# Transposing the first expert chunk's rows half by half, with its four banks copied out by two engines

## The chip, the cores and the metric

The kernel runs on one core of one Trainium2 chip. The metric is the device time of one execution in microseconds. The engines go by the profile's names: PE (TensorE's matmuls; PEld are its weight loads), DVE (VectorE), ACT (ScalarE), POOL (GpSimd) and SP (SyncE); a name with a q at its end (PEldq, ACTq) is that engine's sequencer, which reads the instructions in their order.

## What is computed

One layer of a streaming encoder for 2048 new frames and 8 x 16 running ones (2176 rows of 1024 numbers, all f32): a mixer with two kinds of heads, then a mixture of experts, then a norm. Only the mixture matters here. Each row picks one of 4 groups and then 2 of its 8 experts; every expert is a gated MLP with three 2 MB weight matrices.

```python
def expert_ffn(xb, wg, wu, wd):
    return (jax.nn.silu(xb @ wg) * (xb @ wu)) @ wd

def hier_moe(x, ...):
    grp = jnp.argmax(g_logits, axis=-1)                  # 1 of 4 groups
    top_v, top_i = lax.top_k(e_in, TOP_K_INNER)          # 2 of its 8 experts
    gates = p_grp * jax.nn.softmax(top_v, axis=-1)
    # rows are sorted by expert, run through expert_ffn, and summed per row by gate
    y = jax.ops.segment_sum(y_sorted * g_sorted[:, None], tok_sorted, num_segments=N)
```

## The kernel before

**Mixer.** A loop over groups of 256 rows computes both mixers, norms the rows for the mixture, stores them to `h2_rows` in HBM, routes them, and scatters a (row number, gate) pair to `slot_table` in HBM, each expert having slots of its own.

**Plan.** When the last group is routed, DVE works out from the counts per expert a list of chunks (`plan`, a row of integers: expert, first slot, and where each chunk size ends). A chunk is up to 180 rows of one expert; there are five sizes, 180 first. PE moves two diagonals onto one partition by matmuls into bank `ps0` (L999), and DVE copies them out to `plan` (L1580), which frees the bank.

**First chunk's rows.** Meanwhile POOL reads the first chunk's 180 row numbers (`load_index_at`, tile `idx_in`) and calls `gather` (L696): two indirect DMAs, one for each half of 90 rows, each 90 x 4 KB, into `xg` (the profile calls the tile `ri`, since it is laid over that one). Both add 16 to one semaphore, `xg_loaded`.

**Pre stage.** PE waits for both halves, and `columns("pre", 0, 0, CH)` (L1010) transposes them, 16 transposes of 90 rows by 128 columns into the banks `xT0` to `xT3`, which are `ps0` to `ps3` here. `xT0` stands in the bank that the plan leaves. ACT copies the four banks out to `xTm` (`x_columns`, L1171; the profile calls all tiles of this stage `w_out_sb`).

**Size loads.** Behind that, each of PE, ACT and DVE reads five chunk bounds out of `plan` into registers (`size_ends`, L380), since they are the bounds of its loops over chunks. On PE and ACT these loads stand behind the pre stage in program order, on DVE behind the copy of the plan. PE then waits for the copy of `xT3` and goes into the loop.

**Chunk loop.** For each chunk PE runs the gate and up matrices (L1025, four banks of 2 x 8 matmuls of 128 x 128 weights), transposes the next chunk's rows (L1010 again), runs the down matrix (L1037), and transposes the results back (L1046). ACT takes silu of the gate half (L1184), DVE multiplies it by the up half (L1611). Between its second and third multiplication of a chunk, DVE's program has `add_rows`: it waits for the rows of sums that the chunk before must be added to (`part`, the profile's `gate_sb`; fetched by POOL at L735 with row numbers from `idx_out`), makes their store indices (L1588), and adds two halves (L1595). The first chunk has this step too, on rows that stand for nothing.

**POOL's order** around it: `gather` of chunk 0, two register loads of the plan, a wait for `xg_loaded` at 32, then `load_index(1)` (L692, the row numbers of chunk 1), `gather` of chunk 1, two small index DMAs, `idx_out` (L692), then `fetch_rows` (L735). SP, once the plan is out, loads expert 1's three matrices (6 MB).

All of this is raw code: each engine runs its own program in written order, and semaphores are written by hand. `wait_full`, `wait_free` and `wait_out` wait for a bank that is written, free, or copied out.

Of the kernel before, what the change touches and what calls it, by code (L numbers as in the profile page):

```python
# [13 lines left out]
P = 128  # L14
# [19 lines left out]
CH = SIZES[0]  # L34
# [88 lines left out]
def hymba_step(nc, a):  # L123

    with ExitStack() as ctx:  # L125
# [3 lines left out]
        def sem(name):  # L129
            return ctx.enter_context(nc.semaphore(name))  # L130
# [188 lines left out]
        plan_ready = sem("plan_ready")  # L319
        w_loaded = [[sem(f"w_loaded{i}{x}") for x in ("gu", "d")] for i in range(2)]  # L320
        ix_loaded = sem("ix_loaded")
        xg_loaded = sem("xg_loaded")
        sg_ready = sem("sg_ready")
        nx_loaded = sem("nx_loaded")
        none_loaded = sem("none_loaded")
# [32 lines left out]
        def wait_out(eng, seg, it, job):  # L358

            eng.wait_ge(psum_read[JOBS.bank(seg, job)], JOBS.before(seg, it, job) + 1)  # L360

        def full(seg, job):
            return psum_full[JOBS.bank(seg, job)]
# [14 lines left out]
        def size_ends(eng):  # L378

            return [0] + [eng.value_load(plan[0:1, 2 * P + k:2 * P + k + 1], min_val=2 * k + 2, max_val=P - 2)  # L380
                          for k in range(len(SIZES))]
# [213 lines left out]
        def _(pool):  # L595
# [98 lines left out]
            def gather():  # L694
                for h in range(2):
                    pool.indirect_dma_start(xg[:, h, :], None, h2_rows,  # L696
                                            bass.IndirectOffsetOnAxis(ap=idx_in[:, h, 0:1], axis=0),
                                            bounds_check=NTOK - 1, oob_is_err=False).then_inc(xg_loaded, 16)


            load_index_at(0, idx_in, ix_loaded)
# [17 lines left out]
                pool.wait_ge(moe_carry, n)  # L719
                carry(pool).then_inc(moe_carry, 1)  # L720

            pool.wait_ge(xg_loaded, 32)
            load_index(1, idx_in, ix_loaded)
            pool.wait_ge(ix_loaded, 32)
            wait_full(pool, "pre", 0, "xT3")
# [42 lines left out]
            def finish(q, more):  # L768

                pool.wait_ge(ia_ready, q + 1)  # L770
                for h in range(2):
                    pool.wait_ge(added, 2 * q + 1 + h)
                    carried(7 * q + 1 + h)
                    pool.indirect_dma_start(acc, bass.IndirectOffsetOnAxis(ap=idx_a[:, h, 0:1], axis=0),
                                            ysb[:, h, :], None,
                                            bounds_check=NTOK - 1, oob_is_err=False).then_inc(part_stored, 16)
                if more:
                    pool.wait_ge(xg_loaded, 32 * q + 64)
                    load_index(q + 2, idx_in, ix_loaded)
                roots(q)  # L780

                pool.wait_ge(nx_loaded, 16 * q + 16)
                pool.wait_ge(part_stored, 32 * q + 32)
                carried(7 * q + 4)
                nc.gpsimd.tensor_copy(idx_out[:], idx_nx[:]).then_inc(io_ready, 1)
                pool.wait_ge(io_ready, q + 1)
                carried(7 * q + 5)
                fetch_rows()
                row_numbers(q + 1)

                if more:
                    pool.wait_ge(ix_loaded, 16 * q + 48)
                    wait_full(pool, "chunk", q, "xT3")
                carried(7 * q + 6)
                if more:
                    gather()
                    load_index(q + 1, idx_nx, nx_loaded)
                store_rows(q, 7 * q + 7)
# [5 lines left out]
            carried(7 * chunks + 2)  # L804
            roots(chunks)
            store_rows(chunks, 7 * chunks + 4)
            pool.wait_ge(xg_loaded, 32 * chunks + 32)
            pool.wait_ge(nx_loaded, 16 * chunks)  # L808
            pool.wait_ge(part_stored, 32 * chunks)  # L809
            pool.wait_ge(y_stored, 32 * chunks + 64)  # L810
# [3 lines left out]
        def _(pe):  # L814
# [186 lines left out]

            def columns(seg, q, n, size):

                pe.wait_ge(xg_loaded, 32 * n + 32)
                for j in PAIRS:
                    bank = wait_free(pe, seg, q, f"xT{j}")
                    for k in range(2):
                        for h in range(2):
                            at, n = k * CH + h * HF, max(size // 2, TMIN)
                            mm = pe.transpose(bank[:, at:at + n], xg[0:n, h, (2 * j + k) * P:(2 * j + k + 1) * P],  # L1010
                                              ident[0:n, 0:n])
                    mm.then_inc(full(seg, f"xT{j}"), 1)

            columns("pre", 0, 0, CH)
            wait_out(pe, "plan", 0, "plan")
            ends = size_ends(pe)
            wait_out(pe, "pre", 0, "xT3")

            def chunk(q, i, size):
# [37 lines left out]
        def _(act):  # L1057
# [109 lines left out]
            def x_columns(seg, q, size):  # L1167
                for j in PAIRS:
                    bank = wait_full(act, seg, q, f"xT{j}")
                    both = bank[:, 0:2 * CH].rearrange("p (x n) -> p x n", n=HF)[:, :, 0:size // 2]  # L1170
                    nc.scalar.copy(xTm[:, 2 * j:2 * j + 2].rearrange("p k h n -> p (k h) n")[:, :, 0:size // 2], both)\  # L1171
                        .then_inc(read(seg, f"xT{j}"), 1)
# [19 lines left out]
                        .then_inc(read("chunk", f"r{i}0"), 1)  # L1192

            act.nop().then_inc(ysq_ready, 1)
            x_columns("pre", 0, CH)
            wait_out(act, "plan", 0, "plan")
            ends = size_ends(act)
            for k, size in enumerate(SIZES):
# [6 lines left out]
        def _(dve):  # L1205
# [373 lines left out]
            dve.wait_ge(plan_ready, 1)  # L1579
            V.tensor_copy(plan[0:1, 0:2 * P], bank[0:1, 0:2 * P]).then_inc(read("plan", "plan"), 1)  # L1580
            wait_out(dve, "plan", 0, "plan")
            ends = size_ends(dve)

            def add_rows(n):
# [92 lines left out]
```

## Time and profile before

| what | us |
|---|---|
| time, median of 3 runs | 1716.51 |
| lowest and highest of the 3 | 1713.6, 1717.34 |
| the profiled execution's own time | 1715.8 |
| its span, first to last instruction | 1714.1 |
| mixer, up to about | 803 |
| last routing, plan, first chunk's rows | 803 to 833.75 |
| chunk loop on PE, first matmul to last | 833.75 to about 1691 |
| last stores | to 1714.1 |

The span is what the trace shows; 1.7 us lie around it. Times in the trace count from the span's start. A row of the timeline gives start, length, engine, line, operation, output and inputs, and in square brackets how long the engine had been idle and what released it.

### The profile page before, as it was taken

To read this page: it belongs to the slowest core of one execution; us is meant where nothing else is said; L and a number is where in the kernel's file an instruction comes from. 1 tells how busy PE (TensorE), PEld (TensorE's weight loads), DVE (VectorE), ACT (ScalarE), POOL (GpSimd) and SP (SyncE) were. 2 spreads that over 40 slices of the span, in tenths; PEclk is the share of its full clock that TensorE was granted. 3 is DMA by queue.
4 is the path that set the end of the run, shared out by engine and by line. 5 is a ranking of instruction groups with operands and counts; after the bars stand their busy time and mean duration, and the time that the engine had idled before them with its cause. 6 is when DMAs were issued, how large, how long until landed. Compare 5 with 4: busy or idle time off the path is not lost. (4 is left out here: it accounts for less than half of the span.)

```text
span 1714.1 us, 29999 instructions
## 1 busy us (share of the span) xinstructions
PE 1653.9 (96%) x10522; PEld 1419.0 (83%) x10522; DVE 816.9 (48%) x2079; ACT 411.6 (24%) x867; POOL 599.2 (35%) x950
## 2 busy tenths in 40 slices
PE   7999999999999999997699999999999999999994
PEld 5867676767667686865699999999999999999994
DVE  3548666666666575666332333333333334333433
ACT  2413141313223141313122121221212222222221
POOL 1141111111111011111354454545556555555663
PEclk9999999999999999999799999999999999999997
DMA  9523705142242406075688798989999999999961
GB/s 296 175 74 123 237 8 193 52 138 106 98 147 72 173 21 213 1 209 164 209 271 264 236 306 273 303 271 306 296 304 319 311 310 330 322 312 314 328 221 43
DMA packets 168196, 357.81 MB, mean 209 GB/s; under 512 B 40246, under 2 KB 43223, under 8 KB 165208
## 3 DMA queue, kind: packets, MB, share of 16 engines
q1 hardware_dynamic: 135544, 303.11, 53.3%
q0 software_dynamic: 32608, 54.10, 11.2%
q8 instruction: 30, 0.49, 0.1%
q14 instruction: 14, 0.11, 0.0%
HBM read 330.18 MB, written 70.37 MB: 234 GB/s over the span
## 5 line engine op out<-in xcount | busy, mean ns | idle before, releaser
L374 POOL TENSOR_TENSOR pad<-mhalf 128x1 f32<-128x1 f32 x296 | 115.1, 389 | 916.7 <-DVE slot L1505 225.2
L1025 PE MATMUL ps<-w_out_sb,w_in_sb 128*128 128x156 f32 (+4 forms) x3072 | 395.6, 286 | 1.3 <-ACT w_out_sb L1171 1.3
L1025 PEld LDWEIGHTS ps<-w_out_sb,w_in_sb 128*128 128x128 f32 x3072 | 387.4, 190 | 1.6 <-issue 1.6
L836 PE MATMUL ps<-cols_sb,w_in_sb 128*128 128x256 f32 (+1 forms) x1728 | 360.8, 369 | 0.7 <-ACT cols_sb L1081 0.7
L836 PEld LDWEIGHTS ps<-cols_sb,w_in_sb 128*128 128x128 f32 x1728 | 313.9, 191 | 44.0 <-issue 3.8
L1611 DVE TENSOR_TENSOR w_out_sb<-ps,w_out_sb 128x128 f32<-128x128 f32 (+4 forms) x128 | 39.4, 309 | 376.4 <-ACT w_out_sb L1184 376.4
L1184 ACT ACTIVATE w_out_sb<-ps 128x128 f32<-128x128 f32 (+4 forms) x128 | 37.3, 292 | 470.0 <-PE ps L1025 470.0
L1025 PE MATMUL ps<-w_out_sb,rows_sb 128*128 128x156 f32 (+4 forms) x1024 | 136.9, 285 | 0.0
L1037 PE MATMUL ps<-w_out_sb,w_in_sb 128*128 128x156 f32 (+4 forms) x1024 | 130.6, 288 | 0.8 <-DVE w_out_sb L1611 0.8
L1025 PEld LDWEIGHTS ps<-w_out_sb,rows_sb 128*128 128x128 f32 x1024 | 130.7, 189 | 0.0
L1037 PE MATMUL ps<-w_out_sb,cols_sb 128*128 128x156 f32 (+4 forms) x1024 | 129.9, 288 | 0.0
L1037 PEld LDWEIGHTS ps<-w_out_sb,w_in_sb 128*128 128x128 f32 x1024 | 127.3, 190 | 1.1 <-issue 1.0
L1037 PEld LDWEIGHTS ps<-w_out_sb,cols_sb 128*128 128x128 f32 x1024 | 127.4, 191 | 0.0
L919 PE MATMUL ps<-w_out_sb,cols_sb 128*128 128x512 f32 x280 | 122.5, 592 | 0.0
L860 PE MATMUL ps<-w_in_sb,cols_sb 128*128 128x512 f32 x272 | 119.9, 594 | 0.0
L1617 DVE COPY w_out_sb<-ps 128x256 f32<-128x256 f32 (+4 forms) x128 | 56.5, 453 | 132.7 <-PE ps L1037 132.7
L919 PEld LDWEIGHTS ps<-w_out_sb,cols_sb 128*128 128x128 f32 x280 | 52.7, 190 | 63.6 <-issue 63.6
L860 PEld LDWEIGHTS ps<-w_in_sb,cols_sb 128*128 128x128 f32 x272 | 50.5, 190 | 57.4 <-issue 57.4
L735 POOL DMA_INDIRECT gate_sb<-acc_rows,idx_out x66 | 86.2, 1305 | 30.5 <-issue 21.9
L1191 ACT COPY w_out_sb<-ps 78x512 f32<-78x512 f32 (+4 forms) x64 | 37.2, 581 | 193.5 <-PE ps L1046 193.5
L1074 ACT ACTIVATE h2T<-rows_sb 128x1024 f32<-128x1024 f32 x33 | 34.8, 1054 | 198.4 <-DVE rows_sb L1402 171.5
L1595 DVE SCALAR_TENSOR_TENSOR w_out_sb<-w_out_sb,idx_out,gate_sb 90x1024 f32<-90x1024 f32 x66 | 81.7, 1278 | 0.7
(236 smaller groups left out, 1983.8 us busy)
## 6 DMA issues: line engine op xcount, KB each, us to landing
w_in_sb<-in_w_gate SPq DMA_DIRECT2D x32, 2048.0 KB, 8.9
w_in_sb<-in_w_up SPq DMA_DIRECT2D x16, 2048.0 KB, 20.0
w_in_sb<-in_w_down SPq DMA_DIRECT2D x16, 2048.0 KB, 20.2
rows_sb<-in_w_up SPq DMA_DIRECT2D x16, 2048.0 KB
cols_sb<-in_w_down SPq DMA_DIRECT2D x16, 2048.0 KB
w_out_sb<-in_w_out SPq DMA_DIRECT2D x28, 1024.0 KB, 6.5
w_out_sb<-w_mixed SPq DMA_DIRECT2D x20, 1024.0 KB, 5.9
rows_sb<-in_x SPq DMA_DIRECT2D x34, 512.0 KB, 4.0
```

What stands on the lines that cost most here:

```text
L374: return eng.tensor_tensor(pad[:, n:n + 1], mhalf[:, 0:1], mhalf[:, 0:1], ALU.mult)
L735: pool.indirect_dma_start(part[:, h, :], None, acc, bass.IndirectOffsetOnAxis(ap=idx_out[:, h, 0:1], axis=0), bounds_check=NTOK - 1, oob_i ...
L836: mm = pe.matmul(bank[:, cc * n:(cc + 1) * n], w_in_v[:, k, col:col + P], hT[:, k, 0:n], start=(k == 0), stop=(k == KD - 1))
L860: mm = pe.matmul(bank[:, :], hT[:, k, t * P:(t + 1) * P], w_in_v[:, k, DA:2 * DA], start=(k == 0), stop=(k == KD - 1))
L919: mm = pe.matmul(bank[:, :], lhs[:, k, :], w_q[s][:, k, :], start=(k == 0), stop=(k == 3))
L1025: mm = pe.matmul(bank[:, m * CH:m * CH + size], w[:, k, f * P:(f + 1) * P], xTm[:, k, :, 0:size // 2], start=(k == 0), stop=(k == KD - 1))
L1037: mm = pe.matmul(bank[:, k * CH:k * CH + size], wd_e[i][:, f, d:d + P], hTm[:, f, 0:size], start=(f == 0), stop=(f == KE - 1))
L1184: nc.scalar.activation(sg[:, f, 0:size], bank[:, 0:size], ACT.Silu).then_inc(sg_ready, 1)
L1191: nc.scalar.copy(ysb[0:size // 2, 0, i * BANK:(i + 1) * BANK], bank[0:size // 2, :])\
L1595: V.scalar_tensor_tensor(out=ysb[:, h, 0:D], in0=ysb[:, h, 0:D], scalar=idx_out[:, h, 1:2].bitcast(F32), in1=part[:, h, 0:D], op0=ALU.mult ...
L1611: V.tensor_tensor(hTm[:, f, 0:size], bank[:, CH:CH + size], sg[:, f, 0:size], ALU.mult)\
L1617: V.tensor_copy(yT[:, 2 * j:2 * j + 2, 0:size], pair(bank, size)).then_inc(read("chunk", f"y{j}"), 1)
```

## The change

The semaphore of the gathered rows becomes two, one for each half. Every wait on it becomes two waits: on PE and POOL in the pre stage, and once for each chunk in the loops.

For the first chunk, PE runs `first_columns` in place of `columns`. It waits for half 0 and transposes that half's 8 pieces over the four banks, then waits for half 1 and does the other 8; each bank is told full after its second half. PE's wait ahead of the loop is for the copies of both `xT2` and `xT3`.

ACT copies out banks `xT0` and `xT2`, and DVE `xT1` and `xT3`. DVE's two copies stand behind its copy of the plan and ahead of its size loads.

```diff
-        xg_loaded = sem("xg_loaded")
+        xg_loaded = [sem(f"xg_loaded{h}") for h in range(2)]
...
-                                            bounds_check=NTOK - 1, oob_is_err=False).then_inc(xg_loaded, 16)
+                                            bounds_check=NTOK - 1, oob_is_err=False).then_inc(xg_loaded[h], 16)
...
-            pool.wait_ge(xg_loaded, 32)
+            for h in range(2):
+                pool.wait_ge(xg_loaded[h], 16)
             load_index(1, idx_in, ix_loaded)
...
-                    pool.wait_ge(xg_loaded, 32 * q + 64)
+                    for h in range(2):
+                        pool.wait_ge(xg_loaded[h], 16 * q + 32)
...
-                pe.wait_ge(xg_loaded, 32 * n + 32)
+                for h in range(2):
+                    pe.wait_ge(xg_loaded[h], 16 * n + 16)
...
-            columns("pre", 0, 0, CH)
+            def first_columns():
+
+                for h in range(2):
+                    pe.wait_ge(xg_loaded[h], 16)
+                    for j in PAIRS:
+                        bank = ps[JOBS.bank("pre", f"xT{j}")] if h else wait_free(pe, "pre", 0, f"xT{j}")
+                        for k in range(2):
+                            at = k * CH + h * HF
+                            mm = pe.transpose(bank[:, at:at + HF], xg[0:HF, h, (2 * j + k) * P:(2 * j + k + 1) * P],
+                                              ident[0:HF, 0:HF])
+                        if h:
+                            mm.then_inc(full("pre", f"xT{j}"), 1)
+
+            first_columns()
             wait_out(pe, "plan", 0, "plan")
             ends = size_ends(pe)
+            wait_out(pe, "pre", 0, "xT2")
             wait_out(pe, "pre", 0, "xT3")
...
-            x_columns("pre", 0, CH)
+            for j in (0, 2):
+                bank = wait_full(act, "pre", 0, f"xT{j}")
+                nc.scalar.copy(xTm[:, 2 * j:2 * j + 2].rearrange("p k h n -> p (k h n)"), bank[:, 0:2 * CH])\
+                    .then_inc(read("pre", f"xT{j}"), 1)
...
             wait_out(dve, "plan", 0, "plan")
+            for j in (1, 3):
+                bank = wait_full(dve, "pre", 0, f"xT{j}")
+                V.tensor_copy(xTm[:, 2 * j:2 * j + 2].rearrange("p k h n -> p (k h n)"), bank[:, 0:2 * CH])\
+                    .then_inc(read("pre", f"xT{j}"), 1)
             ends = size_ends(dve)
```

The order of PE's instructions behind the plan's matmuls, before (`ident,ri` are the transposes, `TENSOR_LOAD plan` with its two `ISA` a size load, `psum_read` tells that a bank is copied out):

```order
L1010 MATMUL ps0<-ident,ri 128x90 [waits psum_read0,xg_loaded]
L1010 MATMUL ps0<-ident,ri 128x90 x3
L1010 MATMUL ps1<-ident,ri 128x90 [waits psum_read1]
L1010 MATMUL ps1<-ident,ri 128x90 x3
L1010 MATMUL ps2<-ident,ri 128x90 [waits psum_read2]
L1010 MATMUL ps2<-ident,ri 128x90 x3
L1010 MATMUL ps3<-ident,ri 128x90 [waits psum_read3]
L1010 MATMUL ps3<-ident,ri 128x90 x3
L380 TENSOR_LOAD plan [waits psum_read0]
L380 ISA x2
```

And of the change, at the same place, from the last bank's first half on (the first halves of `ps0` to `ps2` stand ahead in the same way, and the very first waits for `psum_read0,xg_loaded0`):

```order
L1026 MATMUL ps3<-ident,ri 128x90 [waits psum_read3]
L1026 MATMUL ps3<-ident,ri 128x90
L1026 MATMUL ps0<-ident,ri 128x90 [waits xg_loaded1]
L1026 MATMUL ps0<-ident,ri 128x90
L1026 MATMUL ps1<-ident,ri 128x90 x2
L1026 MATMUL ps2<-ident,ri 128x90 x2
L1026 MATMUL ps3<-ident,ri 128x90 x2
L380 TENSOR_LOAD plan [waits psum_read0]
L380 ISA x2
```

The wait for the second half now stands in the middle of the transposes; the size loads stand behind all 16 as before.

On DVE, behind the plan's diagonals, before:

```order
L1578 CAST plan<-pairs 1x6 [waits psum_full0]
L1580 CAST plan<-ps0 1x256 [waits plan_ready]
L380 TENSOR_LOAD plan [waits psum_read0]
L380 ISA x2
L380 TENSOR_LOAD plan
```

And of the change:

```order
L1599 CAST plan<-pairs 1x6 [waits psum_full0]
L1601 CAST plan<-ps0 1x256 [waits plan_ready]
L1605 COPY w_out_sb<-ps1 128x360 [waits psum_full1,psum_read0]
L1605 COPY w_out_sb<-ps3 128x360 [waits psum_full3]
L380 TENSOR_LOAD plan
L380 ISA x2
```

The two copies have moved in ahead of DVE's five size loads, which now come behind the transposes.

## Rows read from the trace of the kernel before

**Rows 1.** PE's waits from 800 to 860 us: waiting line and releaser, total, times, longest.

```profile
PE ps L1025 <- ACT w_out_sb L1171: 1.3, 1, 1.3
PE ps L1037 <- DVE w_out_sb L1611: 0.8, 1, 0.8
```

**Rows 2.** Busy time of each engine by stretch, granted clock, DMA share, GB/s.

```profile
824.00:826.00 2.00, 0.00 (x0) 0.00 (x0) 1.72 (x10) 0.00 (x0) 1.69 (x2) 0.50 0.26 45
826.00:827.00 1.00, 0.01 (x1) 0.04 (x1) 0.77 (x4) 0.00 (x0) 0.13 (x1) 0.50 0.68 258
827.00:828.00 1.00, 1.00 (x4) 0.88 (x4) 0.00 (x0) 0.00 (x0) 0.00 (x0) 0.50 0.72 143
828.00:829.00 1.00, 0.18 (x1) 0.00 (x0) 0.57 (x2) 0.00 (x0) 0.00 (x0) 0.50 0.61 213
833.75:839.50 5.75, 5.75 (x19) 5.75 (x20) 0.00 (x0) 1.28 (x1) 0.82 (x1) 0.50 1.04 392
...
858.00:1691.00 833.00, 831.39 (x7024) 829.74 (x7024) 300.39 (x537) 184.75 (x445) 454.48 (x698) 1.00 0.90 289
```

**Rows 3.** Timeline of the pre stage, all engines: start, length, engine, line, operation.

```profile
826.99 1.19 PE L999 MATMUL ps<-diag,ones 128*128 128x128 f32 x4 [13.04 <-DVE diag L1576]
...
828.41 0.41 DVE L1580 CAST plan<-ps 1x256 int32<-1x256 f32 x1
...
829.77 2.66 PE L1010 MATMUL ps<-ident,ri 90*128 90x90 f32 x16 [1.59 <-DMA ri<-h_rows,idx_in]
...
830.66 2.26 ACT L1171 COPY w_out_sb<-ps 128x360 f32<-128x360 f32 x4 [16.63 <-PE ps L1010]
...
831.48 0.59 POOL L692 DMA_DIRECT2D idx_in<-slot_table  x1 [5.35 <-ACT w_out_sb L1171]
...
833.75 2.30 PEld L1025 LDWEIGHTS ps<-w_out_sb,w_in_sb 128*128 128x128 f32 x8 [1.59 <-issue]
```

**Rows 4.** Size loads, line 380: count, length min/median/max in ns, first and last start.

```profile
L380 DVEq TENSOR_LOAD <-plan x5: 299/316/557, 828.9 to 832.0; - x5
...
L380 PEldq TENSOR_LOAD <-plan x5: 295/311/492, 829.8 to 832.8; - x5
...
L380 PEldq SEQ_ASSERT  x5: 18/18/28, 830.6 to 833.4; - x5
L380 ACTq TENSOR_LOAD <-plan x5: 275/280/478, 832.5 to 834.8; - x5
```

**Rows 5.** Timeline of chunk 0 up to its down matrix.

```profile
838.68 1.03 POOL L696 DMA_INDIRECT ri<-h_rows,idx_in  x1 [6.61 <-DMA idx_in<-slot_table]
...
842.10 0.35 DVE L1611 TENSOR_TENSOR w_out_sb<-ps,w_out_sb 128x180 f32<-128x180 f32 x1 [9.32 <-ACT w_out_sb L1184]
...
851.29 1.07 POOL L735 DMA_INDIRECT gate_sb<-acc_rows,idx_out  x1 [8.58 <-DMA idx_out<-slot_table]
...
854.92 0.16 DVE L1588 SCALAR_TENSOR_TENSOR idx_a<-gate_sb,tok 90x2 uint32<-90x2 f32 x1 [7.59 <-DMA gate_sb<-acc_rows,idx_out]
...
855.18 2.48 DVE L1595 SCALAR_TENSOR_TENSOR w_out_sb<-w_out_sb,idx_out,gate_sb 90x1024 f32<-90x1024 f32 x2
...
856.19 1.41 PE L1010 MATMUL ps<-ident,ri 90*128 90x90 f32 x16
...
856.63 1.08 POOL L374 TENSOR_TENSOR pad<-mhalf 128x1 f32<-128x1 f32 x1 [2.42 <-DVE w_out_sb L1595]
...
857.58 0.59 DVE L1611 TENSOR_TENSOR w_out_sb<-ps,w_out_sb 128x180 f32<-128x180 f32 x2
...
858.39 0.87 PE L1037 MATMUL ps<-w_out_sb,w_in_sb 128*128 128x180 f32 x4 [0.80 <-DVE w_out_sb L1611]
```

**Rows 6.** DVE's copies of a 128x360 bank in the chunk loop: busy us, mean ns.

```profile
L1617 DVE COPY w_out_sb<-ps 128x360 f32<-128x360 f32 x16 | 8.5, 530 | 24.7 <-PE ps L1037 24.7
```

**Rows 7.** Single instructions on POOL and its sequencer: ns min/median/max, first and last start.

```profile
L374 POOL TENSOR_TENSOR pad<-mhalf x296: 184/198/1194, 5.6 to 1701.1; 128x1 f32<-128x1 f32 x148
...
L692 POOLq MOVE idx_in<-slot_table x2: 29/29/29, 830.9 to 859.2; - x2
```

More of the change, by code:

```diff
@@ L806, in _ @@
             store_rows(chunks, 7 * chunks + 4)
-            pool.wait_ge(xg_loaded, 32 * chunks + 32)
+            for h in range(2):
+                pool.wait_ge(xg_loaded[h], 16 * chunks + 16)
             pool.wait_ge(nx_loaded, 16 * chunks)
@@ L1012, in columns @@
                     mm.then_inc(full(seg, f"xT{j}"), 1)
-            columns("pre", 0, 0, CH)
+            def first_columns():
+                for h in range(2):
+                    pe.wait_ge(xg_loaded[h], 16)
[8 more added lines that the diff above has]
+            first_columns()
             wait_out(pe, "plan", 0, "plan")
             ends = size_ends(pe)
+            wait_out(pe, "pre", 0, "xT2")
             wait_out(pe, "pre", 0, "xT3")
```

## The prediction

> **What bounds the kernel now.** I read the stages first. In the chunk loop PE is busy for 831.39 of 833.00 us [rows 2], so whatever delays or hastens PE there goes to the end one for one, unless PE waits for something with a clock of its own. The second view is therefore the list of PE's waits from the last routing through chunk 0 [rows 1]. Two matter: 1.3 us ahead of the chunk loop's first matmul (L1025), and 0.8 us ahead of chunk 0's down matrix (L1037). The change works on the first, and the question is what ends each last. The third view is the timeline of the two places [rows 3, 5], with the sequencers' register loads beside it [rows 4], since a wait put down to ACT may really be PE's own queue.
>
> **The pre stage as it runs.** PE's 16 transposes begin at 829.77, when both halves have landed, and end at 832.43 (829.77 + 2.66). ACT's four copies end at 832.92 (830.66 + 2.26). The chunk's first matmul comes at 833.75 [rows 3], 0.83 us after the copy that the profile names as its releaser. The handover from the plan's copy-out is not shown to be that slow, so something else is late: PE's five size loads. They are issued from 829.8 to 832.8, and the last one's bounds test is issued at 833.4 [rows 4], after the copy's end. From there it is 0.35 us to the first matmul, with the branch into the loop between, and PEld's row indeed calls its idle time "issue" [rows 3]. So **the size loads, not the transposes or the copies, set the start of chunk 0**: 829.8 plus 3.6 us plus 0.35 us.
>
> **When the loads begin.** PE's first load is issued at 829.8, just as the transposes' wait for the gather ends, though the plan that it reads has been ready since 828.82 (828.41 + 0.41) [rows 3, 4]. ACT shows the same: its first load is issued at 832.5, where its fourth copy starts (832.92 less a quarter of the four copies, about 0.5, gives 832.4), and not before [rows 3, 4]. In both rows the sequencer passed engine instructions that were ready but unfinished, and did not pass one that still waited for a semaphore.
>
> **The change part by part.**
>
> *Transposes of half 0, moved ahead.* The traffic of the gathers is 45 GB/s for 2 us, then 258, 143 and 213 for 1 us each [rows 2]: 90 + 258 + 143 + 213 KB, about 704 KB of 2 x 369 KB (90 rows of 4 KB each). Half 0's 369 KB have moved by about 827.1 if the halves go in order. The last bytes move just before 829.0 and PE starts at 829.77, so 0.8 us from last byte to start; half 0 would be usable at about 827.9. It isn't the last condition: bank `ps0` is free only at 828.82, when the plan is copied out [rows 3]. With 0.1 us for the handover, transposes start at about 828.95 in place of 829.77, 0.82 us earlier. If the halves interleave instead, the bound is 829.77 and nothing moves. Eight transposes take 1.33 us (half of 2.66), to 830.3, when half 1 has been there since 829.77; the other eight end at about 831.6 in place of 832.43.
>
> *Copies on two engines.* Banks now become full every 0.33 us (two transposes) in place of 0.66. ACT's copy takes at most 0.57 us (2.26 / 4) and DVE's 0.53 us [rows 6]. The last one, `xT3` on DVE, would run from about 831.7 to 832.25, 0.7 us earlier than now.
>
> *Size loads, the same five, behind the transposes.* Between them and the half that comes last stands the wait for half 1, over at 829.77 as now. So PE's first load is issued at 829.8 again, the last test at 833.4, and L1025 starts at 833.75 again: **0 us**. The bounds: if the sequencer passes the waiting transposes, loads start at 829.0 and end at 832.6, behind the copy's 832.25, and L1025 starts at 832.95: 0.8 us gained. If the interleaved transposes hold up a load, some tenths are lost. I take 0, by the two rows of PE and ACT.
>
> The Trainium skill's page "Advanced Engine Details and Errata", section "Sequencer Loop", speaks for the other bound: an engine instruction is pushed into its queue and waits for semaphores there, while the sequencer reads on to control instructions. By that rule the loads would pass the waiting half and the start would come 0.8 us earlier. This trace doesn't agree, with 829.8 and 832.5 as the first loads' times on PE and ACT; the second bound stays as a rival.
>
> *What an earlier start would bring.* Chunk 0's next wait is L1037 at 858.39. Its releaser is DVE's third and fourth multiplications, at 857.58 + 0.59, and these stand behind `add_rows` in DVE's program: the two adds of 2.48 us from 855.18, which wait for the fetch that POOL issued at 851.29, when `idx_out` had landed [rows 5]. That chain starts at POOL's L692 at 831.48 [rows 3] and goes over the row numbers' landing (838.68), a gather and `idx_out`; it waits for both halves and the plan, as now, and never for PE's transposes or the copies. PE's own work ends at 857.60 (856.19 + 1.41). So PE, if 0.8 us early, waits 1.6 us in place of 0.8, and starts L1037 at 858.39 again. A late start is covered in the same way, up to 0.8 us. This is the second cover, and it stands even if the first falls.
>
> *DVE's size loads, later.* They are issued from 828.9 to 832.0 now [rows 4]; behind the copies they start at about 831.7 and end some 3.6 us later, at 835.3. DVE's next work for PE is at 842.10 [rows 5]: 6.8 us of cover. ACT's loads start about 1 us earlier; nothing waits for them.
>
> *Two waits in place of one*, on PE and POOL, for each of 33 chunks. The nearest row for a small sequencer step is 29 ns on POOL [rows 7]: at most 33 x 0.029 = 1.0 us if none were hidden. PE loses 1.6 us in all of the loop's 833 [rows 2] although its queue already holds such steps, so I take 0.
>
> *DVE's two copies beside POOL.* They fall at about 831.1 to 832.25, when POOL issues L692 (831.48, 0.59 us). One row shows POOL held while DVE works: L374 took 1.08 us at 856.63, beside DVE's L1595, against a median of 0.198 [rows 5, 7]. At that row's size, 0.9 us at most, it would delay the chain that ends at L1037. L1595 reads two tiles of SBUF, the copies read a PSUM bank, so I take 0.
>
> The Trainium skill's page "SBUF — State Buffer", section "Who interferes with whom", has copies among the DVE operations that can lock GpSimd out; the page "VectorE: DVE Perf Modes", section "Mode 2×_2P", needs the source in SBUF for it. No run here shows the two together; by the first alone the sum would be +0.5 us, by both 0.
>
> **Sum.** 0 at L1025, 0 at L1037, 0 in the loop. The profiled execution would be 1715.8 again, 0.7 under the median of its three runs; I forecast the median, **1716.5 us**.
>
> **Rivals.**
>
> - *The whole gain arrives.* The sequencer passes the second half's wait (0.8 us at L1025), and the fetch's landing comes early enough in that execution that L1037 doesn't absorb it. For it: landings vary. Against it: the chain would have to be over 1.6 us earlier than in this trace, with nothing in the change that hastens it. Time: 1716.5 - 0.8 = 1715.7. With the granted clock still at 0.50 (1.2 GHz) until 839.50 [rows 2], half of this is lost if the clock rises at the same time as now.
> - *POOL is held by DVE's copies* (slower). Place: L692 at 831.48. Price: 0.5 us for a copy's length, 0.9 at the held row's size, passed on through `idx_out`, the fetch and `add_rows` to L1037, where PE has no slack in that direction. It decides as soon as a copy overlaps L692. Time: 1717.0 to 1717.4.
> - *The change doesn't do what it says*: the halves interleave, and half 0 is usable no earlier than half 1. Then transposes stay at 829.77; DVE's copies still help by some tenths ahead of a start that they don't set. Time: 1716.5.
>
> **How the numbers follow.** Forecast 0.78, whole gain 0.09, POOL held 0.06, halves interleaved 0.05, something that no row shows 0.02. A measurement of this kernel can tell about 0.2% (3.4 us) from no change, and none of these reaches that. The three runs of before lie 2.9 under to 0.8 over their median, so a new median may scatter by a good 1 us either way, more below than above. The range goes from the whole gain less 1.7 (1714.0) to POOL held plus 0.8 (1718.0). Chances: within 0.2% 0.92, and 0.04 on either side, left to scatter and to what no row shows.
>
> **What would show it.** In the profile after: transposes in two groups or one from about 828.95, ending near 831.6; ACT and DVE with two copies each; PE's size loads still from 829.8 to 832.8, and L1025 still at 833.75 or within 0.2 us of it, counted from the second half's landing; L1037 still released by DVE's L1611 with a wait of about 0.8 us, and at the same distance from POOL's fetch. Wrong would be: loads issued at 829.0; L1037 without a wait; L692 on POOL longer than 0.6 us; a loop that is longer than 833 us by about 1 us, which would be the doubled waits; or a gain over 1 us, for which I have no mechanism.

## Result: about 2.5 us slower, lost in the chunk loop and not where the change was made

Timed in turns with the kernel before: 1717.43 us (median of 22 runs) against 1714.74 (22 runs), a ratio of **1.0014, 95% interval 1.0008 to 1.0020**, or some 2.4 us (the two medians lie 2.7 us apart). A second set of the unaltered changed kernel gave 1.0021 (1.0012 to 1.0030). The profiled execution of the changed kernel has a span of 1715.0 us; its plan was copied out 2.2 us sooner than in the profiled execution of before, ahead of anything that the change touches, so times below are counted from a common event.

**The pre stage.** Timeline of the changed kernel, all engines (start, length, engine, line, operation, count, idle time before and its releaser):

```profile
826.23 0.41 DVE L1601 CAST plan<-ps 1x256 int32<-1x256 f32 x1
...
826.79 2.63 PE L1026 MATMUL ps<-ident,ri 90*128 90x90 f32 x16 [0.79 <-DVE plan L1601]
...
828.56 1.06 ACT L1215 COPY w_out_sb<-ps 128x360 f32<-128x360 f32 x2 [16.69 <-PE ps L1026]
...
828.93 1.06 DVE L1605 COPY w_out_sb<-ps 128x360 f32<-128x360 f32 x2 [2.29 <-PE ps L1026]
829.36 0.59 POOL L692 DMA_DIRECT2D idx_in<-slot_table  x1 [5.42 <-ACT w_out_sb L1215]
...
831.90 2.46 PE L1043 MATMUL ps<-w_out_sb,w_in_sb 128*128 128x180 f32 x7 [2.47 <-issue]
```

Counted from the plan's copy-out, the transposes start 0.56 us behind it (826.79 - 826.23) where they started 1.36 behind it [rows 3]: the 0.8 us are there. The first matmul of chunk 0 comes 5.67 us behind it (831.90 - 826.23), where it came 5.34 behind [rows 3]: nothing of the gain arrives. The 0.3 us that it comes later isn't the change's: the second half landed 1.57 us behind the copy-out here (827.80) and 1.31 behind it before (829.72). Counted from that landing, the first matmul comes 4.10 us later in this trace and 4.03 in the trace of before; in E2 and G1 below, which have the new first chunk too, it is 4.13 and 4.09. Its idle time is "issue", as before. The size loads of PE's sequencer (count, ns min/median/max, first and last start):

```profile
L380 PEldq TENSOR_LOAD <-plan x5: 307/308/498, 827.9 to 830.8; - x5
...
L380 PEldq SEQ_ASSERT  x5: 18/18/28, 828.6 to 831.4; - x5
```

The first load is issued at 827.9; the second half's last landing signal is at 827.80 in the trace. Chunk 0's down matrix, from the timeline:

```profile
855.55 0.59 DVE L1636 TENSOR_TENSOR w_out_sb<-ps,w_out_sb 128x180 f32<-128x180 f32 x2
...
856.36 1.94 PE L1055 MATMUL ps<-w_out_sb,w_in_sb 128*128 128x180 f32 x11 [0.54 <-DVE w_out_sb L1636]
```

It is still released by DVE's third and fourth multiplications, 30.13 us behind the copy-out against 29.98 before [rows 3, 5]. So by the start of chunk 0's down matrix the change is worth nothing and costs no more than 0.2 us.

**The chunk loop.** Stretches of before (first fence) and of after (second): us, then busy us and count of PE, PEld, DVE, ACT and POOL, granted clock, DMA share, GB/s.

```profile
858.00:1691.00 833.00, 831.39 (x7024) 829.74 (x7024) 300.39 (x537) 184.75 (x445) 454.48 (x698) 1.00 0.90 289
1387.00:1485.00 98.00, 98.00 (x898) 97.81 (x897) 37.23 (x68) 22.48 (x56) 56.99 (x88) 1.00 0.99 319
1484.00:1536.00 52.00, 51.78 (x484) 51.59 (x483) 18.90 (x35) 12.64 (x32) 29.15 (x46) 1.00 0.98 319
```

```profile
858.00:1691.00 833.00, 830.18 (x7015) 828.16 (x7014) 299.44 (x536) 182.77 (x441) 451.33 (x695) 1.00 0.90 288
1387.00:1485.00 98.00, 96.70 (x878) 96.31 (x876) 37.32 (x68) 21.80 (x55) 54.72 (x88) 1.00 1.00 318
1484.00:1536.00 52.00, 49.85 (x464) 49.61 (x464) 18.84 (x35) 13.07 (x32) 28.89 (x45) 1.00 0.96 322
```

In the two short stretches, where the rows of chunks 20 to 26 are transposed, PE is busy 1.3 and 1.9 us less; in the rest of the loop it is not less busy than before. There the DMA engines are nearly as full as PE (a share of 0.96 to 1.00 in the two traces), though the mean over the loop is 0.90 in both. PE's waits behind chunk 0, of before and then of after (total us, times, longest):

```profile
PE ps L1010 <- DMA ri<-h_rows,idx_in: 0.2, 1, 0.2
```

```profile
PE ps L1014 <- DMA ri<-h_rows,idx_in: 2.5, 3, 1.1
```

PE waits for gathered rows ahead of a chunk's transposes. Of these waits, the one that both traces of the changed kernel show at over 1 us is chunk 26's, and it starts on POOL. POOL's timeline in the pass that asks for chunk 26's rows, before and after:

```profile
1520.80 0.19 POOL L374 TENSOR_TENSOR pad<-mhalf 128x1 f32<-128x1 f32 x1
1521.59 1.01 POOL L696 DMA_INDIRECT ri<-h_rows,idx_in  x1 [0.60 <-issue]
1525.09 1.01 POOL L696 DMA_INDIRECT ri<-h_rows,idx_in  x1 [2.48 <-issue]
```

```profile
1520.33 0.19 POOL L374 TENSOR_TENSOR pad<-mhalf 128x1 f32<-128x1 f32 x1
1524.02 1.01 POOL L696 DMA_INDIRECT ri<-h_rows,idx_in  x1 [3.49 <-issue]
1525.34 1.01 POOL L696 DMA_INDIRECT ri<-h_rows,idx_in  x1 [0.30 <-issue]
```

POOL's sequencer stops once in this pass, and no wait accounts for it ("issue"): from one of its register instructions to the next it takes 3.5 us, where 0.58 us is usual at that place, so what follows is some 2.9 us late. (The texts below call this the stop of 3.25 us, counted from the last start or end on POOL's engine.) Before, the stop stood between the two halves of the gather (3.50 us from one to the other, where 1.3 is usual, as in the last two lines); now it stands ahead of the first half (3.69 us behind L374, where it was 0.79). And PE, before and after:

```profile
1534.26 1.17 PE L1010 MATMUL ps<-ident,ri 66*128 66x66 f32 x16
```

```profile
1535.02 1.22 PE L1014 MATMUL ps<-ident,ri 66*128 66x66 f32 x16 [1.03 <-DMA ri<-h_rows,idx_in]
```

### The profile page after: what moved, and what is told of

Read it like the earlier page. It is cut to its first block and busy times, and to the rows that moved or that the text cites. A ratio compares the mean times of both kernels' runs of the same rounds, so it can differ in the third digit from the quotient of the medians.

```text
span 1715.0 us, 30065 instructions
## 1 busy us (share of the span) xinstructions
PE 1652.3 (96%) x10522; PEld 1419.1 (83%) x10522; DVE 817.5 (48%) x2081; ACT 410.3 (24%) x865; POOL 598.4 (35%) x950
## 5 line engine op out<-in xcount | busy, mean ns | idle before, releaser
L374 POOL TENSOR_TENSOR pad<-mhalf 128x1 f32<-128x1 f32 x296 | 115.2, 389 | 920.7 <-DVE slot L1526 225.2
L1043 PE MATMUL ps<-w_out_sb,w_in_sb 128*128 128x156 f32 (+4 forms) x3072 | 395.8, 287 | 2.5 <-issue 2.5
L1043 PEld LDWEIGHTS ps<-w_out_sb,w_in_sb 128*128 128x128 f32 x3072 | 387.5, 190 | 2.7 <-issue 2.7
L1043 PE MATMUL ps<-w_out_sb,rows_sb 128*128 128x156 f32 (+4 forms) x1024 | 136.9, 286 | 0.0
L1043 PEld LDWEIGHTS ps<-w_out_sb,rows_sb 128*128 128x128 f32 x1024 | 130.8, 189 | 0.0
```

Source lines behind the costliest of these rows:

```text
L374: return eng.tensor_tensor(pad[:, n:n + 1], mhalf[:, 0:1], mhalf[:, 0:1], ALU.mult)
L1043: mm = pe.matmul(bank[:, m * CH:m * CH + size], w[:, k, f * P:(f + 1) * P], xTm[:, k, :, 0:size // 2], start=(k == 0), stop=(k == KD - 1))
```

## Experiments

Three theories. **W**: the doubled waits in the loop cost time by themselves (theory A in most of the texts below; B is POOL's part of it). **C**: the first chunk's new order costs it. **P**, formed after the first four runs: the place of POOL's stop. All kernels keep the whole computation.

### Which part of the change (E1, E2)

E1 takes the changed kernel's two semaphores with the first chunk as it was; E2 the reverse.

```diff
 E1 (against the changed kernel)
-            first_columns()
+            columns("pre", 0, 0, CH)
 ...
-            for j in (0, 2):                      # ScalarE's two copies; VectorE's two are gone too
+            x_columns("pre", 0, CH)
 E2 (against the changed kernel)
-                for h in range(2):
-                    pe.wait_ge(xg_loaded[h], 16 * n + 16)
+                pe.wait_ge(xg_loaded, 32 * n)     # in the loop; the first gather has two of its own
```

> The changed kernel with the first chunk put back as it was: its transposes start when both halves are there, and ScalarE copies all four banks. What stays of the change is the pair of landing semaphores, and with it two waits in place of one on PE and on POOL in each of the 33 passes of the loop. The whole computation is kept. Theory A (the doubled waits in the loop cost the time, PE's above all): slower than before by 2 to 3 us, all of it in chunks 19 to 30, where the trace of after loses 0.30, 0.37, 0.90 and 1.20 us at the transposes of chunks 20, 22, 24 and 26. Theory C (the first chunk's new order costs it, by what it moves of the phase of everything behind it): within 0.5 us of before.

> The complement: the first chunk is transposed half by half and copied out by two engines as in the changed kernel, with a pair of semaphores of its own; the gathers in the loop signal one semaphore, and PE and POOL wait once in a pass, as before. The whole computation is kept. Theory A: within 0.5 us of before. Theory C: slower by 2 to 3 us. By my prediction of the first chunk alone: 0 us, since the next matmuls start when the size loads let them.

E1: 1717.36, ratio **1.0016 (1.0007 to 1.0025)**. E2: 1715.66, ratio **1.0005 (0.9996 to 1.0014)**; before 1715.04. So the pair of semaphores in the loop brings the loss without the new first chunk. The times alone leave C a part, since E2's interval reaches up to 1.0014; the traces leave it none behind chunk 0 (E2's chunks 18 to 32 take 342.28 us, before's 342.03, E1's 345.71). In E1's trace chunks 20 to 24 lose next to nothing; the loss comes at chunk 26, with a wait of 2.07 us, and at chunk 27, with 1.7 us at a lower clock (below). E2's trace has the stop between the halves, as before.

### Is it the number of waits (E3, E4, E7, F3, G3)

One semaphore, as before, but more waits on it in each pass (the five edits in one sketch; M and K are 1 where a run isn't named).

```diff
-                pe.wait_ge(xg_loaded, 32 * n + 32)
+                for _ in range(K if seg == "chunk" else 1):    # E3, F3: 2; E7: 4; G3: 6
+                    pe.wait_ge(xg_loaded, 32 * n + 32)
-                    pool.wait_ge(xg_loaded, 32 * q + 64)
+                    for _ in range(M):                         # E4, F3: 2; G3: 6
+                        pool.wait_ge(xg_loaded, 32 * q + 64)
```

> The kernel before, with PE alone waiting twice for the landed rows in each pass of the loop (the same semaphore, the same value, so the second wait is always met). The whole computation is kept. Theory A, with PE as its place: slower by 2 to 3 us, with a landing-to-start time of about 0.23 us in place of 0.12 us in the chunks that wait for their gather. Theory B (POOL's added wait, or the place of POOL's code, costs the time): within 0.5 us of before. A sum that simply adds 33 times the 0.105 us of a blocked start would give 3.5 us; only the chunks that wait for their gather pay, so some 10 of them would give about 1 us.

> The kernel before, with POOL alone waiting twice for the landed rows in each pass of the loop, PE once. The whole computation is kept. Theory A, with PE as its place: within 0.5 us of before. Theory B (POOL's chain: store, wait, next index load, next gather, each put off by the added wait): slower by 2 to 3 us, with each gather of chunks 20 to 30 issued later by some tenths of a us.

> The kernel before, with PE waiting four times for the landed rows in each pass of the loop (three of them always met at once). The whole computation is kept. It measures the price of a further wait: if each adds 0.105 us to a blocked start, the landing-to-start time is about 0.12 + 3 x 0.105 = 0.44 us in the chunks that wait for their gather, and with 2 to 4 such chunks the whole is slower by 1 to 2 us than before; had all 32 chunks to pay, it would be 10 us. If met waits cost nothing, before's time within 0.5 us.

> The kernel before, with one semaphore, but PE and POOL both wait twice on it in each pass of the loop: the sum of E3 and E4. The whole computation is kept. If the waits' own price is what is left beside the stop, 0.5 to 1.5 us slower than before, with the stop between the halves of chunk 26's gather. If doubled waits on both engines make up the whole loss (E1: 2.3 us), 2 to 3 us slower, and then it is not the pair of semaphores. If waits cost nothing that can be measured: before's time.

> The kernel before, one semaphore, with PE and POOL both waiting six times on it in each pass of the loop, five of them met at once. The whole computation is kept. If F3's 1.6 us were the price of one added wait on each engine, five of them cost 5 to 8 us. If the added waits are met while the engine waits for something else anyway, before's time within 1 us. Landing to PE start in the chunks that wait: 0.12 + 5 x 0.05 to 0.105 us, 0.4 to 0.65 us.

| run | waits on PE / POOL | ratio to before | landing to PE start, blocked |
|---|---|---|---|
| E3 | 2 / 1 | 1.0007 (0.9998 to 1.0016) | 0.23 us |
| E4 | 1 / 2 | 1.0004 (0.9995 to 1.0013) | 0.12 us |
| E7 | 4 / 1 | 1.0001 (0.9992 to 1.0010) | 0.33 us |
| F3 | 2 / 2 | 1.0010 (1.0001 to 1.0019) | 0.23 us |
| G3 | 6 / 6 | 1.0002 (0.9993 to 1.0011) | 0.44 us |

A further wait does put off a blocked start, by 0.1 us for the second and some 0.05 for each one more (landing signal to first transpose, read from the traces). But only the one to three chunks that are blocked pay, and six waits on both engines give before's time. F3 alone leaves 1 out, barely; with five times its added waits G3 doesn't, so W falls as the cause of the whole loss (G3's interval still allows it 1.9 us; the traces below allow it less). In all five traces the stop stands between the halves of chunk 26's gather.

### Where POOL's stop stands (E5, E6, F1, F2, G1, G2)

I tried to move it by adding DMAs ahead of the loop: plain loads (E5: one, on before; E6: seven, on the changed kernel), and gathers of 8 bytes a row (F1: one, on before; F2 and G1: seven, on the changed kernel; G2: seven, on before). The edits are put together in one sketch; K is the number of added DMAs, and they stand in different places ahead of the loop.

```diff
+            for i in range(K):                                         # E5, E6: this load alone
+                load_index_at(0, spare[:, 2 * i:2 * i + 2, :], spare_loaded)
+                pool.indirect_dma_start(spare[:, i, :], None, table,   # F1, F2, G1, G2
+                                        bass.IndirectOffsetOnAxis(ap=spare_ix[:, 0, 0:1], axis=0),
+                                        bounds_check=NE * SLOTS - 1, oob_is_err=False).then_inc(spare_loaded, 16)
```

> The kernel before with one more small load on POOL's DMA queue (an index list into a spare tile, after the first chunk's gathers, read by nobody). The whole computation is kept. In the traces so far POOL's sequencer stops for 3.25 us at its 173rd DMA and again 119 or 120 DMAs later, in chunk 14 and in chunk 26: between the two halves of chunk 26's gather in before, E2, E3 and E4, but ahead of its first half in after and E1. Theory P (the place of that stop is what costs the time): the added load moves the stop by one DMA, ahead of the first half in chunk 26, PE then waits 1 to 2 us there, and the whole is slower by 1.2 to 2.2 us than before. If the stop doesn't go by the count of DMAs it stays where it is, and the time is that of before, within 0.5 us. Theory A (the waits themselves): no change.

> The changed kernel with seven more small loads on POOL's DMA queue in the same place, so that the stop, if it goes by the count of DMAs, falls on the stores of the final rows, behind the gathers. The whole computation is kept. Theory P: of the 2.4 us lost, 1.2 to 2.2 come back, so 1715.3 to 1716.2 where before is 1715.0, and PE's wait at chunk 26 falls from about 1.0 us to 0.3 us or less. Theory A: slower than before by 2 to 3 us still.

> The kernel before with one added gather by an index list (8 bytes a row into a spare tile, read by nobody) on POOL ahead of the fetch of chunk 0's partial rows. The whole computation is kept. E5 and E6 showed that plain loads don't move POOL's stop of 3.25 us; in all runs so far 141 such gathers and scatters precede its first place, and 237 (236 in after, E1, E6) its second. Theory P (the place of the stop costs the time, and it goes by this count): both stops come one DMA earlier, ahead of the first half of the gathers of chunks 14 and 26; PE then waits 1 to 2 us at chunk 26, and the loop from chunk 1 to chunk 32 is 1 to 2 us longer than before's 823.7; the whole 1 to 2 us slower. If the stop doesn't go by this count, it stays where it is, and the time is that of before.

> The changed kernel with seven such added gathers by an index list, so that the stops, if they go by this count, fall between the halves of the gather one pass earlier (chunk 25) and on the store of final rows. The whole computation is kept. Theory P: of the 2.5 us of loss 1 to 2 come back; PE's wait at chunk 26 is under 0.3 us. The added gathers stand near chunk 0's fetch and may cost up to 1 us there. Otherwise: chunk 26 still waits 1 us or more, and the loss stays.

> The changed kernel once more, unaltered, beside the runs above on the same chip: a second trace of it. Expected 2.4 us slower than before (1 to 3.4); the stop again ahead of the first half in chunk 26, with PE waiting 1 us or more there, if its place belongs to this program; between the halves, if the place is chance.

> The changed kernel with seven added gathers of 8 bytes a row on POOL, three behind the first chunk's gather and four ahead of chunk 0's fetch, where POOL waits. The whole computation is kept. Theory P (the place of the stop): as in F2 the stop comes behind the gathers of chunks 14 and 26, PE's wait at chunk 26 is under 0.4 us, the stretch from chunk 18 to chunk 32 takes 341.9 to 343.3 us as in the kernels without the loss (344.5 to 345.7 in those with it), and the time is that of G2 within 0.7 us. Theory W (the doubled waits): 2 us slower than G2, with the loss still in chunks 20 to 26.

> The kernel before with the same seven added gathers in the same places: the control for G1. The whole computation is kept. If the added gathers cost nothing by themselves: before's time within 1 us, with 341.9 to 343.3 us from chunk 18 to chunk 32 if the stop is not ahead of a gather. If the stop lands ahead of the first half of chunk 26's gather here, 1.2 to 2.2 us slower, which would be theory P shown without the change.

The unaltered changed kernel, run again beside F1 and F2, gave 1718.71 (before's runs beside it 1713.94) and the ratio of 1.0021 quoted above, with the stop ahead of the first half again. E5 came out at 1.0002 (0.9993 to 1.0011), E6 at 1.0011 (1.0002 to 1.0020), G1 at 1.0009 (1.0000 to 1.0018), G2 at 1.0000 (0.9991 to 1.0009).

Moving the stop on purpose failed in E5, E6, F1, G1 and G2: the stop stood where it stands without the added DMAs, so it goes neither by the count of DMAs nor by that of gathers. In F2 it moved, behind both halves of the gather and the row numbers' load, to the first scatter of results (L766):

```profile
1532.39 1.02 POOL L699 DMA_INDIRECT ri<-h_rows,idx_in  x1 [0.60 <-issue]
1533.71 1.01 POOL L699 DMA_INDIRECT ri<-h_rows,idx_in  x1 [0.30 <-issue]
1534.74 0.61 POOL L695 DMA_DIRECT2D idx_nx<-slot_table  x1
...
1537.97 1.00 POOL L766 DMA_INDIRECT out_y<-gate_sb,idx_y  x1 [2.39 <-issue]
```

That is the trace that tells most: the changed kernel, two semaphores and all, without the stop ahead of chunk 26's rows. Its chunks 18 to 32 take 341.94 us, before's 342.03. (Its own time, 1.0070, is no measure: from chunk 1's transposes to chunk 2's it takes 10.3 us longer than the changed kernel, 43.4 against 33.1, which its added gathers bring. F1 is 2.9 us longer there than before, 36.3 against 33.4, at 1.0022.) Worked out from the starts of the transposes in every trace, in us; the middle columns count from the start of chunk 25's transposes:

```
kernel          chunks   gather 26: issued  its rows  PE comes  PE late,   PE late,
                18-32    half 0    half 1   landed    by itself chunk 26   chunks 19-25
before          342.03   11.64     15.14    24.06     24.31     0.00       0.52
E2              342.28   11.73     15.22    24.46     24.31     0.27       0.51
E3              342.98   11.64     15.13    24.48     24.31     0.39       1.00
E4              342.42   11.73     15.22    24.13     24.31     0.00       0.56
E5              343.22   11.87     15.36    24.51     24.31     0.32       1.38
E7              342.26   11.63     15.12    24.20     24.31     0.22       0.53
F1              343.78   11.64     15.14    24.60     24.31     0.41       1.83
F3              342.14   10.88     14.37    23.54     24.31     0.00       0.65
G2              341.43   11.75     15.24    23.97     24.34     0.00       0.04
G3              342.55   11.64     15.13    24.26     24.31     0.38       0.64
F2              341.94   11.75     13.07    23.50     24.31     0.00       0.53
after           344.87   14.51     15.82    25.28     24.31     1.19       2.08
after, again    344.49   14.52     15.85    25.69     24.31     1.61       0.82
E1              345.71   14.51     15.83    26.31     24.31     2.23       0.32
E6              345.52   14.51     15.83    25.56     24.34     1.44       2.55
G1              344.77   14.63     15.95    25.76     24.31     1.68       0.00
```

Chunks 2 to 18 take 448.31 to 448.41 us in all sixteen. Behind them there are two kinds. With the stop ahead of the first half, rows land 25.3 to 26.3 us behind chunk 25's start, and PE is 1.2 to 2.2 us late; in all others they land at 23.5 to 24.6, and PE is at most 0.4 late. The two kinds don't overlap in the first column: 344.5 to 345.7 against 341.4 to 343.8, a mean of 345.1 against 342.5. Only part of the lateness is the late issue itself: with the stop ahead, the second half goes out at 15.8 to 16.0 in place of 14.4 to 15.4 (F2 aside), some 0.7 us later, and then takes 9.5 to 10.5 us to land, in place of 8.7 to 9.5. In F2, whose halves also go out 1.3 us apart and not 3.5, it takes 10.4 us. So in these traces the rows land later behind a second half that follows the first closely than behind one held up by the stop. The timed ratios go with the kinds: 1.0014, 1.0021, 1.0016 (E1), 1.0011 and 1.0009 with the stop ahead; 1.0000 to 1.0010 (F3) without, F1 and F2 left aside. The two lots touch, so the times support the division into kinds but don't prove it.

G1 against G2 is the change alone, both with the same added gathers: 344.77 against 341.43 in the traces, with the stop ahead in one and between in the other. Their timed medians are only 1.1 us apart (1717.95 and 1716.83), and their intervals overlap (1.0000 to 1.0018, 0.9991 to 1.0009). G1's profiled execution was also its slowest, at 1721.33, so the 3.3 us of the traces may be more than its usual loss. Behind G1's wait the granted clock was also lower. Stretches of G1 ahead of chunk 26 and behind its transposes' start:

```profile
1528.00:1537.00 9.00, 8.55 (x77) 8.36 (x75) 3.30 (x7) 0.97 (x4) 6.92 (x9) 1.00 0.92 280
1538.00:1543.00 5.00, 4.93 (x36) 4.94 (x37) 0.37 (x2) 2.21 (x6) 1.71 (x4) 0.66 1.03 376
```

The granted clock fell from 1.00 (2.4 GHz) to a mean of 0.66, that is, to 0.5 (1.2 GHz) for part of the stretch, after an idle time of 1.52 us; in E1 it did so after 2.07 us. Chunks 26 to 32 took 147.3 us in these two, 145.6 to 146.1 in the rest. In the three other traces with the stop ahead, with idle times at chunk 26 of 1.03 us (after), 1.28 (E6) and 1.45 (after, again), it didn't fall.

In G1 the second half of the first chunk's rows landed late, which sets the two halves of its transposes apart. PE's rows, and the loads of its sequencer:

```profile
831.10 1.46 PE L1041 MATMUL ps<-ident,ri 90*128 90x90 f32 x8 [3.06 <-DMA ri<-h_rows,idx_in]
833.75 1.46 PE L1041 MATMUL ps<-ident,ri 90*128 90x90 f32 x8 [1.18 <-DMA ri<-h_rows,idx_in]
837.79 0.96 PE L1058 MATMUL ps<-w_out_sb,w_in_sb 128*128 128x180 f32 x2 [2.58 <-issue]
```

```profile
L383 PEldq TENSOR_LOAD <-plan x5: 301/311/492, 833.8 to 836.6; - x5
```

The loads begin with the second eight transposes, 2.7 us behind the first eight.

### The gather ahead of the fetch (E8)

If a late gather is where the time is paid, asking earlier should win it back.

```diff
                 roots(q)
+                if more:
+                    pool.wait_ge(ix_loaded, 16 * q + 48)
+                    wait_full(pool, "chunk", q, "xT3")
+                carried(7 * q + 4)
+                if more:
+                    gather()
 ...
                 fetch_rows()
 ...
-                if more:
-                    gather()
```

> The changed kernel with one move in POOL's pass: the next chunk's gather is issued ahead of the fetch of the partial rows, some 3 us after the index list has been asked for plus its landing, in place of behind the fetch. The whole computation is kept. If the loss is paid where PE waits for a late gather, in chunks 20 to 27, whatever makes it late, then gathers that are issued about 5 us earlier land before PE needs them, all PE waits for the gather vanish, and the time is that of before or up to 0.7 us better: 1714.3 to 1715.0 against 1715.0, 2.4 to 3 us faster than the changed kernel. If the waits cost time by themselves (on the sequencers of PE and POOL in every pass), 2 to 3 us slower than before still. A risk: the partial rows land later and VectorE's sums wait for them.

1770.21, ratio 1.0313 (1.0299 to 1.0327): 54 us slower. PE waits for no gather any more, in any chunk, but:

```profile
PE ps L1057 <- DVE w_out_sb L1638: 35.3, 15, 5.1
```

and on DVE, where the profile of the changed kernel has 5.0 us in 5 such waits:

```profile
DVE idx_a L1615 <- DMA gate_sb<-acc_rows,idx_out: 124.7, 26, 9.3
```

The risk named in the expectation was the outcome: the fetch of the partial rows, put behind the two halves of the gather, became late for VectorE's sums, and PE's down matrix waits for what stands behind these on VectorE. These waits are 35.3 of the 54 us. The granted clock was 0.96 on the mean from 1300 to 1740 us of this trace, where the loop of the changed kernel has 1.00; 0.04 of 440 us, some 17 us by this estimate, is most of the rest. Whether an earlier gather would win the 2.5 us back is not shown, since E8 lost far more elsewhere.

## Why the prediction was wrong, step by step

- **Transposes moved ahead, copies on two engines**: right. Forecast from 828.95 to 831.6 with copies to 832.25; counted from the plan's copy-out that is what the trace shows (826.79 to 829.42 and 829.99, some 2.2 us sooner throughout, as the plan was).
- **Size loads set the start of chunk 0**: right. They begin at the second half's landing, and counted from it L1043 starts at the same distance as before (4.10 and 4.03 us), not 0.8 earlier. G1 shows it best: transposes at 831.10 and 833.75, the first load at 833.8. The rule of the Trainium skill's page "Advanced Engine Details and Errata", section "Sequencer Loop", by which the sequencer reads on past a waiting instruction, doesn't agree with these rows: the loads stand behind the waiting transposes and begin only when their wait is over.
- **Second cover at the down matrix, VectorE's late loads**: right; a wait of 0.54 us on the same releaser. **POOL held by VectorE's copies**: didn't happen. L692 took 0.59 us with two DVE copies beside it. E2, which has all of this, is at 1.0005 (0.9996 to 1.0014).
- **"Two waits in place of one"**, bounded at 1.0 us and taken as 0: this is the step that failed, though not by its price for a wait. The pair of semaphores in the loop costs 2.4 to 2.7 us where I put nothing (the whole change 1.0014, E1 1.0016), and six waits on one semaphore cost nothing that can be told (G3 1.0002). What the step left out is that splitting `xg_loaded` is an edit of POOL's loop, and that in chunks 20 to 30 a gather has little room. In the trace of before those rows land at most 1.3 us ahead of the time at which PE comes for them, two of them up to 0.3 us behind it (chunks 22 and 24), where those of chunks 1 to 19 land 1.3 to 9.4 us ahead. I read "PE 831.39 of 833.00" [rows 2] as a loop bound by PE, and passed over the DMA share of 0.90 in the same row; cut into stretches, the same view shows 0.99 between 1387 and 1485 us. Every part of the prediction on cover was about the first 30 us, none about the loop.
- **What moved into the missing room**: the stop on POOL, 2.9 us late for what follows, twice in the loop in every trace (chunks 14 and 26). Ahead of chunk 26's first half it costs PE 1.2 to 2.2 us, of which 0 to 0.4 were there anyway; in two of the five such traces the clock's fall adds 1.7. The rest of the difference, some 0.4 us on the mean, lies in chunks 19 to 25, where the waits scatter from 0 to 2.6 us in one kind and from 0 to 1.8 in the other; that part I don't count as explained.
- **The size of what can be told**: I said that 0.2% is about what a measurement can tell, and gave 0.92 to less. The ratio is inside 0.2%, but its interval excludes 1, and the second set of the same kernel and E1's set have the same sign. That the time of 1717.43 lies inside my range is luck: the range was set about 1716.5, where before's three runs had their median, and over 22 runs that median was 1714.74. (Its upper end was also added up wrongly: 1717.4 and 0.8 make 1718.2, not 1718.0.)

**Open.** Why POOL stops, and what sets the place. Its two places are 12 passes apart in every trace, 301 to 303 us apart in most and 340 in E8, so it goes with the loop's progress and not with time. Loads of instructions by DMA don't explain it directly: in 17 traces none of them overlaps any of the 34 stops. Ten of ten traces with one semaphore in the loop have it between the halves in chunk 26; five of seven with two have it ahead of the first (F2 has it behind the gather; E8, with another order, between the two halves of the fetch). So the pair of semaphores goes with the stop's place in this program, but the mechanism wasn't found, and a kernel with one semaphore and the stop ahead of the gather was not made, so the stop's price is shown by these two kinds of traces and by F2, and not by the stop alone.

## What to carry to other kernels

Before an edit of a loop is costed at zero, cut the loop into stretches and look for those where two resources tie: a mean of 0.90 hid 150 us at 0.98 to 0.99, where a transfer that lands over 1 us late is a wait of PE. A split semaphore changes the programs of all engines that wait on it, and here a stall that no dependency shows moved with it; keep the split to the place that needs it (E2 does, at 1.0005). And where two transfers are issued by one engine, see first whose consumer comes first (E8: 54 us).

## What was not expected of the hardware

- POOL's sequencer stops without a wait, for 3.5 us where 0.58 is usual, twice in its loop, 12 passes of 10 DMAs apart.
- The second of two halves of a gather landed 9.5 to 10.5 us behind its issue when the halves went out 1.3 us apart, and 8.7 to 9.5 us when they went out 3.5 us apart (chunk 26, 16 traces).
- Several waits in a row on PE put a blocked start at 0.12, 0.23, 0.33 and 0.44 us from landing to first transpose with 1, 2, 4 and 6 of them (E4, E3, E7, G3).
- After PE had been idle for 1.52 or 2.07 us in the middle of the loop its granted clock fell to 0.50 for some us (G1, E1); after 1.03, 1.28 and 1.45 us it did not (after, E6, after again).
